# Latent attention: a different order of scores, transposes and value products on TensorE

**Trace summary.** One profiled execution on the slowest core, in us unless ns is written; L12 is line 12 of the kernel. 1 busy time (PEld: TensorE's weight loads), 2 busy tenths in 40 slices (PEclk: granted clock), 3 DMA queues, 4 the chain that ended last, 5 costly groups with the idle time before them and its releaser, 6 DMA issues. The chain is left out here.

```text
span 3364.5 us, 37190 instructions
## 1 busy us (share of the span) xinstructions
PE 2973.2 (88%) x13692; PEld 2296.3 (68%) x13692; DVE 2062.4 (61%) x1983; ACT 1460.3 (43%) x1547; POOL 480.4 (14%) x495
## 2 busy tenths in 40 slices
PE   5999777999997779999997979998988739999994
PEld 3884455666756648888885757886776637888883
DVE  4997464122125668988885634227762268888885
ACT  3112444111102147787764431115651127777773
POOL 0005300000000001111111201009431100000002
PEclk8999899999998889999998989999998769999997
DMA  6112321010106346995224311100012259999995
GB/s 244 47 34 71 124 57 38 35 69 34 69 15 261 126 196 259 392 415 220 80 76 163 111 68 40 48 19 26 1 77 75 115 216 360 392 400 391 401 383 208
DMA packets 113974, 534.57 MB, mean 159 GB/s; under 512 B 15728, under 2 KB 27760, under 8 KB 74048
## 3 DMA queue, kind: packets, MB, share of 16 engines
q1 hardware_dynamic: 91600, 454.07, 35.1%
q0 software_dynamic: 15840, 57.68, 5.2%
q10 hardware_dynamic: 6416, 21.24, 1.7%
HBM read 561.40 MB, written 65.91 MB: 186 GB/s over the span
## 5 line engine op out<-in xcount | busy, mean ns | idle before, releaser
L1763 DVE TENSOR_TENSOR upper_split<-arena,upper_split 128x2048 fp32r<-128x2048 f32 x186 | 415.2, 2286 | 63.3 <-ACT upper_split L1709 63.3
L3081 DVE TENSOR_TENSOR upper_split_experts<-arena,upper_split_experts 128x2048 fp32r<-128x2048 f32 x144 | 328.9, 2292 | 46.0 <-ACT upper_split_experts L3035 44.7
L1709 ACT ACTIVATE upper_split<-arena 128x2048 fp32r<-128x2048 f32 x186 | 342.6, 1914 | 5.2 <-PE banks L177 3.9
L3035 ACT ACTIVATE upper_split_experts<-arena 128x2048 fp32r<-128x2048 f32 x144 | 275.4, 1918 | 95.5 <-PE banks L177 95.5
L175 PE MATMUL banks<-upper_split_experts 128*128 128x512 f32 x768 | 304.1, 396 | 12.4 <-DVE upper_split_experts L3081 12.4
L175 PE MATMUL banks<-upper_split 128*128 128x512 f32 x744 | 296.9, 399 | 11.7 <-DVE upper_split L1763 11.1
L177 PE MATMUL banks<-upper_split_experts 128*128 128x512 f32 x768 | 301.3, 392 | 0.0
L176 PE MATMUL banks<-upper_split_experts 128*128 128x512 f32 x768 | 301.0, 392 | 0.0
L177 PE MATMUL banks<-upper_split 128*128 128x512 f32 x744 | 291.7, 392 | 0.0
L176 PE MATMUL banks<-upper_split 128*128 128x512 f32 x744 | 291.6, 392 | 0.0
L1134 DVE TENSOR_TENSOR upper_latent<-arena,banks 128x512 f32<-128x512 f32 x48 | 33.0, 687 | 340.6 <-PE banks L1079 339.7
(11 more groups left out here) (442 smaller groups left out, 6244.0 us busy)
## 6 DMA issues: line engine op xcount, KB each, us to landing
arena<-in_exp_up_k SPq DMA_DIRECT2D x124, 1024.0 KB
arena<-in_gate_up SPq DMA_DIRECT2D x96, 1024.0 KB, 8.4
arena<-in_exp_down_k SPq DMA_DIRECT2D x62, 1024.0 KB
arena<-in_down SPq DMA_DIRECT2D x48, 1024.0 KB, 7.3
upper_middle<-in_gate_up SPq DMA_DIRECT2D x32, 1024.0 KB, 8.3
upper_middle<-in_down SPq DMA_DIRECT2D x16, 1024.0 KB, 6.9
y<-arena POOLq DMA_DIRECT2D x31, 512.0 KB, 2.9
arena<-in_merge_w SPq DMA_DIRECT2D x8, 1536.0 KB, 7.6
```

What stands on the lines that cost most here:

```text
L1709: a.activation(rounded(high[s]), raw[s], ACT.Copy).then_inc(high_made[up], 1)
L1763: v.tensor_tensor(rounded(low[s]), raw[s], plain(high[s]), ALU.subtract).then_inc(low_made[up], 1)
L3035: a.activation(rounded(high[n % RING]), raw[n % RAW], ACT.Copy).then_inc(high_made, 1)
L3081: v.tensor_tensor(rounded(low[n % RING]), raw[n % RAW], plain(high[n % RING]), ALU.subtract).then_inc(low_made, 1)
```

**Timings so far.**

| | us |
|---|---|
| median of three runs | 3368.93 (3367.58 to 3374.35) |
| the profiled execution, its own time | 3366.2 |
| span of the profiled execution | 3364.5 |
| latent attention, from the first scores to the last value products kept | 371.7 to 571.7 |
| TensorE, busy in 371 to 569 | 153.82 |
| VectorE, busy in 371 to 569 | 123.86 |
| ScalarE, busy in 371 to 569 | 89.94 |
| GpSimd, busy in 371 to 569 | 27.44 |

**Task.**

```python
def block(args):
    qi, i = args
    s = jnp.einsum('bqhd,bkhd->bhqk', qi, k, preferred_element_type=jnp.float32) * scale
    q_chunk = (i * Q_BLOCK + jnp.arange(Q_BLOCK)) // CHUNK
    mask = key_chunk[None, :] <= q_chunk[:, None]
    pr = jax.nn.softmax(jnp.where(mask, s, -jnp.inf), axis=-1).astype(v.dtype)
    return jnp.einsum('bhqk,bkhd->bqhd', pr, v)
```

**Modification.** In each turn of the loop, the scores of two groups on are issued ahead of the group's transposes. The value products of a pair are issued one group later, behind the first transposes of the next pair. VectorE keeps the result of a pair one pair later. Nothing that is computed changes.

```diff
             scores(0)
             scores(1)
             for g in range(G):
-                turn(g)
                 if g + 2 < G:
                     scores(g + 2)
-                if g % 2:
-                    sums(g // 2)
+                turn(g)
+                if g % 2 == 0 and g:
+                    sums(g // 2 - 1)
+            sums(G // 2 - 1)
 
         @block.vector
         def _(v):
...
                     normalise(g + 1)
                 if g + 2 < G:
                     bias(g + 2)
-                if g % 2 == 0 and g:
-                    keep(g // 2 - 1)
+                if g % 2 == 0 and g >= 4:
+                    keep(g // 2 - 2)
+            keep(G // 2 - 2)
             keep(G // 2 - 1)
```

**Outcome.** The kernel needs nearly the same time, 0.33% less.

| | before | after |
|---|---|---|
| median of seven runs each, us | 3368.12 (3362.64 to 3374.35) | 3357.34 (3354.31 to 3359.85) |
| span of the profiled execution, us | 3364.5 | 3355.8 |
| first mask to last keep of the stage, us | 372.57 to 571.38: 198.81 | 373.51 to 562.49: 188.98 |
| end of the stage to the end of the span, us | 2793.1 | 2793.3 |

The ratio is 0.9967, with a 95% interval of 0.9955 to 0.9978: faster by a third of a per cent. Of the 8.7 us between the two spans, the stage won 9.8; it began 0.9 us later, and what follows it took 0.2 us more.

The account below looks back on a forecast made before the run. The prediction took the VectorE-ScalarE exchange of score rows as the bound, stretched only by late scores. Savings of 4 + 5, less 1 us for held copies, made 8 us: 3368.9 - 8 = 3361 us, range 3356 to 3367.

Parts of the forecast that it names:

- A ring of VectorE and ScalarE: In the stage, the two engines hand one score row back and forth; no engine is full and this exchange sets the pace.
- late scores: Scores queued on TensorE behind value products and transposes keep the mask waiting; 13.4 us can be won at most.
- The ring's wait for the exponential: VectorE's waits for ScalarE's exponential, 50.5 us, were said to belong to the exchange between them and stay.
- The pairs of 896 and 1024 keys: Mask waits of 0.33 and 0.60 us should vanish: 0.93 us in each of four head pairs, about 4 us.
- The three changes of head pair: Longest row followed by shortest: mask waits only shrink, as copies wait for value products; 1 to 2.5 us each, 5 together.
- Copies held elsewhere: Copies of transposes held up in other places were counted as a loss of 1 us.
- The slower outcome: Value products at 113 ns hold copy and exponential 0.5 us in 16 of 32 pairs, nothing won: 3377 us; chance slower 0.05.

**Why the prediction was right.**

The medians are 10.8 us apart, the two profiled executions 8.7 us in span. The main cause is that VectorE's mask no longer waits for scores: its waits for TensorE in the stage, 13.4 us beyond the first one, are all gone. Held copies give 3.1 us back: a copy of transposes waits until value products release its buffer, and the next exponential stands behind it. A slower scaling at the start gives back 0.5 more. The stage came out 9.8 us shorter, and what follows it took 2793.3 us where it had taken 2793.1.

- **A ring of VectorE and ScalarE sets the pace, and late scores alone stretch it, by 13.4 us at most.** Right. After, the mask (line 950) has one wait left, 29.3 us at the start; the time from mask to mask between the groups of 896 and of 1024 keys is the ring's own (3.48 us where it had been 4.07). The ring's wait for the exponential, said to stay, went from 50.5 to 53.7 us, and to 50.8 when a second copy buffer freed the held copies.
- **The pairs of 896 and 1024 keys give about 4 us.** Right: 3.72.
- **The three changes of head pair, where the longest row is followed by the shortest, shrink only, to a net of 5 us, as the copy of an even group waits for value products and holds the next exponential.** The mechanism was right, the term too large: 6.83 us of waits went, 2.88 came back as held copies, 3.95 net, with 0.76 us at two of the changes, under the 1 to 2.5 us foreseen for each, and 2.43 at the third. The 3.39 us that the prediction read at one change was not the rule: the other two had 1.72, and only the third was at half clock (1.2 GHz). With a second copy buffer, so that the copy need not wait, the stage became a further 2.84 us shorter, 2.57 of them at the three changes; the kernel's median, 3357.34 us, did not fall with it.
- **Copies held elsewhere cost 1 us.** Too much: 0.23 us at the end. The other 0.48 us that came back is no held copy but the scaling at the start, 0.90 us instead of 0.41, which cancels the 0.49 won there.
- **Left out of the sum:** the two waits of 1.19 and 1.12 us in short groups at half clock. They make up for the two terms above: 9.8 us instead of 8. That the total came near although these terms were off is partly luck.
- **The slower outcome, value products at the slow pace holding copies in half of the pairs,** didn't come: the granted clock stayed at 2.4 GHz from 409 us to the end of the stage.

The prediction added the two moves up as if either would win. Neither does. With the scores ahead of the transposes and the value products left in place, the kernel took 3369.1 us (ratio 1.0005): the 32 value products still stood ahead of the scores at each change of head pair, for up to 3.46 us, half-clock waits grew, and late copies held exponentials there for 0.48 us more each. With the value products late and the transposes ahead of the scores, it took 3366.8 us (1.0004): the value products then came third, and the copy held by them cost 1.06 us in each of the two middle head pairs, where 0.93 had been lost before, and held an exponential for 1.3 us at each change of head pair. Together they took 3357.3, because each takes away what makes the other costly: with the scores already out of the way, late value products follow the transposes at once and are done before the copy matters, except at the changes of head pair and at the end. A second copy buffer on the late value products alone also won, at 3360.3 us, with the scores still behind the transposes, as the copies' waits for value products fell from 37.3 to 10.6 us. That the copy is held is thus shown twice.

ScalarE's part is plain in the trace: an exponential with its input ready at 517.65 began at 518.65, behind a copy that waited 2.10 us. The Trainium skill, TensorE: Matmul & The Clock Gate, under "Architectural detail", calls the queues of ScalarE and VectorE strictly first in, first out; the trace agrees.

The clock alone is no explanation. With added transposes TensorE ran at 2.4 GHz throughout 425 to 550 us in the old order, and the mask still waited 0.33 and 0.60 us in every head pair; and the two waits of 1.72 us at the first two changes of the old kernel fell in stretches at full clock (1.00 in 424 to 432 and in 470 to 478). But it has a share: 4.0 us of the 13.4 (1.67 of the 3.39 at the third change, and the 1.19 and 1.12) came in stretches at 1.2 GHz. They came back, at partly other places, when the old kernel was profiled again. Why the new order holds the clock is open: the two traces that have the whole change show 1.00 in 425 to 550, the others without added work 0.90 to 0.97, and no run separated the cause.

**What to carry to other kernels.**

In an engine that works in program order, put first what the pacing ring waits for next, and let work that nobody awaits fill in behind it; then ask which buffer that late work still holds, and who stands behind the instruction that waits for this buffer. Two moves can each be worth nothing and together win, so one that measures flat alone is not thereby refuted. Read a wait's size at several places before multiplying it: one of the three large waits here was twice as long because of the clock.

**What the runs showed of the hardware.**

In the old order TensorE's clock fell to half while the engine was far from idle: in the 4 us before the fall at about 480 us it was busy for 2.24 us and its longest gap in the record was 0.90 us, and the clock came back only after 486, though TensorE had no gap in those 6 us. The Trainium skill, TensorE: Matmul & The Clock Gate, "A second HAM failure mode: psum-queue depth-cycling", describes, for a bf16 kernel, a clock that swings between its two levels when there are frequent short pauses between groups of matmuls; the stretches of the old order look like that, though no run here tests it. The length of the pauses does not tell the orders apart: in the new order a gap of 1.05 us, up to 479.0 us, went by with the clock at 1.00. Twelve fp32 transposes of 128x128 took 1.48 us at full clock, 123 ns each, where 0.9 us of idle time was there to take them.
